# Head loop: first gate half ahead of the retained values, second cross terms behind the first state update

## What was changed

On TensorE the gate's first half of head i is issued ahead of the retained values, and the first state update ahead of the second cross terms. On ScalarE the SiLU of that half is issued ahead of the first part of the group statistics. Nothing is added or left out.

```diff
@@ def pe_heads
             held[0] = [("v_gn", (6,))]
-        pe_retain(k, pe, i)
         if i < 7:
             pe_g(k, pe, i, 0, held)
         else:
             pe_cg(k, pe, 0, held)
+        pe_retain(k, pe, i)
+        pe_update(k, pe, i, 0)
         pe_cross(k, pe, i, 1)
-        pe_update(k, pe, i, 0)
         if 0 < i < 7:
@@ def act_heads
         act_ssb(k, act, i, 1)
-        act_group(k, act, i, 0)
         if i < 7:
             act_silu(k, act, i, 0)
+        act_group(k, act, i, 0)
         act_group(k, act, i, 1)
```

## The computation

```python
scores = jnp.einsum('blhd,bmhd->bhlm', qc, kc) * dmask[None]
inner = jnp.einsum('bhlm,bmhd->blhd', scores, vc)
cross = jnp.einsum('blhd,bhde->blhe', qc, s) * q_dec[None, :, :, None]
s_new = s * chunk_dec[None, :, None, None] + jnp.einsum(
    'blhd,blhe->bhde', kc * k_dec[None, :, :, None], vc)
...
on = ((o - mu) * lax.rsqrt(var + GN_EPS)).reshape(B, T, R) * gn_g
ret_out = (jax.nn.silu(g) * on).astype(x.dtype)
```

## Baseline

| | |
|---|---|
| Times of three runs | 2362.57, 2408.34, 2652.7 us (median 2408.34) |
| Profiled execution: time, span of the slowest core | 2364.27 us, 2362.5 us |
| Spans of the 8 cores | 2344.4 to 2362.5 us |
| TensorE matmul busy | 2203.3 us (93%) |
| VectorE, ScalarE busy | 865.3 us (37%), 504.1 us (21%) |
| Chain that ended last | TensorE 83%, DMA 7%, ScalarE 5%, VectorE 3%, issue 2% |
| Stretch 400 to 450 us (heads): TensorE, VectorE, ScalarE busy | 43.82, 31.80, 33.15 us |

### One profiled run, no edit

How to read it: one execution, slowest core, us unless ns; L and a number is a source line. 1 busy time by engine, 2 the same in 40 slices (tenths; PEclk the granted TensorE clock), 3 DMA queues, 4 the chain that set the end, 5 groups by cost and what they waited for, 6 DMA issues and landing times.

```text
span 2362.5 us, 33450 instructions; the slowest of 8 cores (2344.4 to 2362.5 us)
## 1 busy us (share of the span) xinstructions
PE 2203.3 (93%) x13265; PEld 1115.1 (47%) x13265; DVE 865.3 (37%) x1309; ACT 504.1 (21%) x969; POOL 107.2 (5%) x203
## 2 busy tenths in 40 slices
PE   2899998889999878999998999999999999999988
PEld 1444554445555334544444554444544544445443
DVE  1332676653223114152457114234144142241416
ACT  2452447661000004222225100000000000000012
POOL 0000000000000000011110000000000000000000
PEclk9999999999999989999999999999999999999999
DMA  8325136467756555799994344444344344443433
GB/s 194 120 105 88 21 70 155 121 152 167 126 104 141 94 101 97 128 158 162 153 159 89 72 72 72 72 72 66 60 66 77 54 72 72 72 68 58 69 74 160
DMA packets 44842, 238.33 MB, mean 101 GB/s; under 512 B 5300, under 2 KB 8084, under 8 KB 22932
## 3 DMA queue, kind: packets, MB, share of 16 engines
q0 software_dynamic: 28656, 174.11, 44.2%
q1 hardware_dynamic: 16036, 62.09, 7.7%
HBM read 389.69 MB, written 20.59 MB: 174 GB/s over the span
## 4 chain that ended last, share of the span: by engine, by line
PE 83%; DMA 7%; ACT 5%; DVE 3%; issue 2%; SPq 0%; POOL 0%; DVEq 0%; ACTq 0%; POOLq 0%
PE PS L347 42%; PE PS L1047 12%; PE PS L736 5%; PE PS L818 5%; PE PS L414 5%; PE PS L797 3%; PE PS L1020 3%; DMA SL<-w_mix_out 2%; PE PS L394 2%; DMA RX<-xprev 1%; PE PS L357 1%; DMA RA<-cv 1%; PE PS L651 1%; PE PS L379 1%; ACT MKV L1208 1%
## 5 line engine op out<-in xcount | busy, mean ns | idle before, releaser
L347 PE MATMUL PS<-RH,SL 128*128 128x512 bf16 (+2 forms) x5616 | 930.1, 326 | 4.7 <-DVE RX L1604 4.2
L347 PEld LDWEIGHTS PS<-RH,SL 128*128 128x128 bf16 x5616 | 475.3, 98 | 455.2 <-issue 9.0
L1848 DVE TENSOR_TENSOR RA<-RA,PS 128x512 bf16<-128x512 f32 x132 | 65.3, 549 | 626.0 <-PE PS L347 623.9
L1047 PE MATMUL PS<-SL,RA 128*128 128x512 bf16 x1296 | 282.6, 379 | 0.7
L1868 DVE TENSOR_TENSOR RX<-RX,PS 128x512 f32<-128x512 f32 x360 | 245.9, 687 | 84.1 <-PE PS L1047 52.3
L1417 ACT ACTIVATE RA<-PS 128x512 f32<-128x512 f32 x132 | 55.4, 492 | 908.0 <-PE PS L347 901.3
L1047 PEld LDWEIGHTS PS<-SL,RA 128*128 128x128 bf16 x1296 | 125.8, 98 | 154.7 <-issue 4.9
L736 PE MATMUL PS<-SL,RA 128*128 128x512 bf16 x576 | 133.7, 394 | 17.9 <-DMA SL<-w_mix_out 17.9
L394 PE MATMUL PS<-RH,SL 128*128 128x512 bf16 (+2 forms) x816 | 143.1, 332 | 1.1 <-DVE RA L1639 0.6
L818 PE MATMUL PS<-SL,RA 128*128 128x512 bf16 x576 | 131.9, 383 | 0.1
L1797 DVE TENSOR_TENSOR RX<-RX,PS 128x512 f32<-128x512 f32 x144 | 96.4, 685 | 48.6 <-PE PS L818 47.9
(11 more groups left out here) (190 smaller groups left out, 1547.8 us busy)
## 6 DMA issues: line engine op xcount, KB each, us to landing
SL<-w_in POOLq DMA_DIRECT2D x24, 1024.0 KB, 11.7
SL<-w_gate POOLq DMA_DIRECT2D x22, 1024.0 KB, 8.4
SL<-w_up POOLq DMA_DIRECT2D x22, 1024.0 KB, 9.6
SL<-w_down POOLq DMA_DIRECT2D x22, 1024.0 KB, 8.3
RA<-ck POOLq DMA_DIRECT2D x32, 512.0 KB, 9.5
RA<-cv POOLq DMA_DIRECT2D x32, 512.0 KB, 11.3
RX<-xp SPq DMA_DIRECT2D x13, 1024.0 KB, 5.7
RX<-xprev SPq DMA_DIRECT2D x8, 1024.0 KB, 9.1
```

The costliest lines, as they stand in the source:

```text
L347: ins = pe.matmul(psf(k, b0 + i, n), w[:, kc, 128 * c:128 * c + 128], src[:, kc, t0:t0 + n], start=kc == 0, stop=kc == KC - 1)
L1047: ins = pe.matmul(psf(k, down_bank(n)), k.hid[:, g % 2, k_, 128 * t:128 * t + 128], w[:, k_, co:co + 512], start=k_ == 0, stop=k_ == 3)
L1848: dve.tensor_tensor(out=k.hid[:, g % 2, i % 4, t0:t0 + n], in0=k.gsb[:, t0:t0 + n], in1=psf(k, bank, n), op=ALU.mult).then_inc(*S["v_hid"] ...
```

## A guess before measuring

The prediction took a ring through all engines, one turn per head, to bound the heads. Six heads at about 2.0 us (12 us) plus about 1.3 us each in first and last made 15 us on 2364: forecast 2378 us, range 2362 to 2396.

## Measured

Change in run time: +1.1%.

The changed kernel takes 2387.35 us (median of four runs, 2386.44 to 2389.48). Against the kernel before (2359.98 and 2362.57 us) the ratio is 1.0112, 95% interval 1.0087 to 1.0136: on 2362 us a loss of about 26 us, 21 to 32. In some executions the cores of one die run at a lower granted clock and the time is up to 17% longer; from here on every time, median and ratio is of executions without that.

A forecast was written before the change was run, and what follows sets the result against it.

The forecast's parts named there:

- a ring through all engines: In the heads: one turn per head bounds the kernel, 24.4 us from one set of transposes to the next.
- The delay of the second state copy: ScalarE, each head: the copy waits for first cross terms now behind the gate's half, starting 2.0 us later (444.85 against 442.83).
- TensorE's order gains nothing back: it only waits longer: TensorE in the heads: the new order wins back no time, so the ring grows by about 2.0 us.
- its row with 24.4 us per turn: Profile row of the kernel before: 24.4 us from one head's transposes to the next, taken as the ring's turn.
- The sum: Whole kernel: 12 us for six heads plus about 1.3 us each in first and last head, together 15 us on 2364.
- the first and the last: Heads where TensorE waits for the 1.06 us state copy between cross terms and a little for rotation: about 1.3 us each.
- the order's term: Six heads with transposes: ScalarE's same work follows the later state copy, about 2.0 us per turn, 12 us.
- The other side: Transposes in six heads: earlier SiLU removes their 2.15 us wait, copy's delay hidden; 13 us back, kernel 2351 us.

## Afterwards

### Why the prediction was right about the delay and wrong about the clock

The change cost 26 us. The main cause is that the gate's half, put ahead of the first cross terms, starts the second state copy 2.2 us later in each head: with the first head, which lost 2.9 us, the order makes 14 to 18 us. The other 8 to 12 us are TensorE's clock, which fell ahead of the transposes in all of the changed kernel's 48 heads that have them (six on each of eight cores) and only in about half of them before; the forecast had no term for it.

**What bounds the heads: right.** The forecast saw a ring through all engines, one turn per head, in which the transposes wait for ScalarE. In the change the matrix work is the same and each turn is longer, 27.6 us against 24.4 in one head of the slowest core of each kernel.

**The delay of the second state copy: right, and the main cause of the loss.** The forecast was that the gate's half, put ahead of the first cross terms, holds up the copy that needs their buffer by 2.0 us. Measured from the end of the rotation product, the copy started after 2.92 us before and after 5.14 us with the change, 2.2 us later, and it stood idle 2.24 us for those cross terms. Putting the gate's half alone back behind the retained values and first cross terms brought the time to 0.09% over the kernel before (interval -0.01 to 0.20), and putting only the first cross terms ahead of the gate brought it to 0.29% (-0.01 to 0.58), against 1.12% for the whole change.

**"TensorE's order gains nothing back: it only waits longer": this is the step that failed.** The forecast priced TensorE's longer waiting as waiting alone and took the work behind the wait as unchanged, without a reason for it. In the changed kernel TensorE's granted clock fell to 0.50 in the wait ahead of the transposes, and the transposes and the first part of the gate's second half, which are themselves links of the ring, ran 5 us at 1.2 GHz. The stretch from the transposes to the SiLU of the gate's second half took 5.2 us at full clock, 6.06 us in the mean over all heads and cores before (26 of 48 heads were slow, that is over 6 us), and 7.56 us after (48 of 48 slow): 1.5 us more per head, some 9 us over six heads. The runs confirm it. With idle products that keep TensorE busy in this wait, the changed kernel lost only 0.35% instead of 1.12%, 15 us less by the medians and 18 by the ratios, and the kernel before gained 0.26%, 6 us; the difference, 9 to 12 us, is the clock's share by the times (8 us by the starts of the convolution). The forecast also took the kernel before as it was, and its row with 24.4 us per turn was one of the slow heads; others took 22.7 us.

**The sum.** Forecast 15 us: six heads at 2.0, the first and the last at about 1.3. With the idle products, that is with the full clock in both kernels, the change cost 14 us by the ratios (0.35% and 0.26% together) and 18 us by the start of the convolution, so the order's term was about right: a turn took 2.1 us more (24.84 against 22.73 us). What it had too small there was the first head: from that head's state products to the next head's scores the kernel took 20.7 us before and 23.6 after, 2.9 us more. The rest of the 26 us is the clock, which had no term. The forecast time, 2378 us, is therefore 9 us short of 2387.35, and the range reached it only by its width.

**The other side: fell, and was named rightly as not likeliest.** The forecast's way to a gain was that the SiLU, ahead of the statistics, would take away the 2.15 us wait of the transposes. That wait grew to 2.6 to 2.9 us; only its releaser changed, from the SiLU to the copy of the sample tokens' output, as the last of the same pieces of work.

**A page beside it.** The Trainium skill, "TensorE: Matmul & The Clock Gate", section "HAM oscillation — how this bites in real kernels", says that a loop with a wait in every pass can lose the full clock anew in each pass. By that rule the trace of the changed kernel agrees: all 48 heads were slow. The kernel before has a wait in each pass too and lost the clock in 26 of 48 heads only. The page's example is a longer wait, for DMA; here it is one of 2.6 to 2.9 us for ScalarE.

**Open.** Which head keeps its clock was not settled. The kernel with the gate's half put back had waits of 2.6 to 2.9 us ahead of the transposes, as long as those of the changed kernel, and was slow in 23 of 48 heads only. So the length of this one wait doesn't decide it. The changed kernel has further waits in each head, of 0.65 us for the rotation product and 0.77 us for the state copy in one head of the slowest core. With the first cross terms alone ahead of the gate the one was mostly 0.26 us and the other gone, and 27 of 48 heads were slow, but the wait ahead of the transposes was shorter too (2.2 to 2.4 us). No run took the further waits away alone.

### What to carry to other kernels

Before moving independent work of a busy engine forward, look at what stands behind it in the same queue: if it releases a buffer that another engine on the ring waits for, the moved work's whole time may go into the ring (here 3.6 us of gate, 2.2 of them seen). Split a block so that its small releasing part (here the first cross terms, 0.4 us) goes first. And where TensorE waits for some 2 us in each pass of a loop, read the granted clock behind the wait, and count a lengthened wait with what the clock may cost the work behind it.

### What the runs showed of the hardware that was not expected

The clock can fall in a wait of little more than 2 us: in the kernel before it stayed at 1.00 through one wait of 2.16 us (398 to 400 us) and was at 0.54 behind another of 2.15 us (445 to 447 us), on one core and with the same work around both. Idle matrix products in the wait, 9 of 128x512 in the kernel before and 11 in the changed one, kept the full clock in all 48 heads of each, and thrown-away work so made the kernel before 0.26% faster (0.13 to 0.38).
